# Part of each output projection moved into the attention stage before it, with the partial sum kept in DRAM

## The edit

The last head's attention stage also multiplies the first K tiles of the output projection (three in layer 0, two in layer 1) with heads that were finished earlier. It does so in 16 pieces of 128 tokens by 512 channels, all through one PSUM bank. Each piece is added on VectorE to alpha*x, held in two slots of a buffer of the stage; a finished tile of 128 tokens goes to a DRAM scratch and the next tile of x is loaded into its slot. The output stage multiplies the remaining K tiles and adds the scratch in place of alpha*x. The heads of one K tile more are split ahead, and the splits of the projection weights run in GpSimd's idle places of the last two heads.

```diff
+class Partial:
...
+    def load(self, sp, n):
+        if 2 <= n < self.ahead + 2:
+            sp.wait_ge(self.heads_low, n - 1)
+        elif n >= 2:
+            sp.wait_ge(self.part_out[n % 2], 16 * ((n - 2 - self.ahead) // 2 + 1))
+        src, k = (self.OT, n) if n < self.ahead else (self.x, n - self.ahead)
+        sp.dma_start(self.raw[:, n % 2], src[k * P:(k + 1) * P, :]).then_inc(self.part_in[n % 2], 16)
+    def store(self, sp, t):
+        slot = (self.ahead + t) % 2
+        sp.wait_ge(self.part_added, 2 * t + 2)
+        sp.dma_start(self.x_part[t * P:(t + 1) * P, :], self.raw[:, slot]).then_inc(self.part_out[slot], 16)
...
+    def high(self, act, k):
+        act.wait_ge(self.part_in[k % 2], 16 * (k // 2 + 1))
+        self.nc.scalar.activation(self.XTh[:, k], self.raw[:, k % 2], ACT.Copy).then_inc(self.heads_high, 1)
+    def low(self, pool, k):
+        pool.wait_ge(self.heads_high, k + 1)
+        self.nc.gpsimd.tensor_tensor(out=self.XTl[:, k], in0=self.raw[:, k % 2], in1=self.XTh[:, k].bitcast(F32),
+                                     op=ALU.subtract).then_inc(self.heads_low, 1)
+    def product(self, pe, r):
+        t, half = r // 2, r % 2
+        if r:
+            pe.wait_ge(self.part_added, r)
+        for k in range(self.tiles):
+            for n, (o, w) in enumerate(((self.XTh, self.wh), (self.XTh, self.wl), (self.XTl, self.wh))):
...
+        last.then_inc(self.part_done, 1)
+    def add(self, dve, r):
...
+        if r % 2 == 0:
+            dve.wait_ge(self.part_in[n % 2], 16 * (n // 2 + 1))
+        dve.wait_ge(self.part_done, r + 1)
+        self.nc.vector.scalar_tensor_tensor(out=at, in0=at, scalar=self.alpha, in1=self.out[:], op0=ALU.mult,
+                                            op1=ALU.add).then_inc(self.part_added, 1)
```

```diff
             store_table(1)
-            head(H - 1, False, False, False)
-            sp.wait_ge(w_low, 3 * H)
+            sp.wait_ge(stack_low, 4 * H)
...
+            part.load(sp, 0)
+            part.load(sp, 1)
+            store(H - 2, 2)
+            for n in range(2, part.ahead + 2):
+                part.load(sp, n)
+            store(H - 2, 3)
+            part.store(sp, 0)
+            part.load(sp, part.ahead + 2)
+            store(H - 1, 0)
+            for t in range(1, 3):
+                part.store(sp, t)
+                part.load(sp, part.ahead + t + 2)
+            store(H - 1, 1)
+            sp.wait_ge(w_low, 3 * H + 3)
             prefetch.start(sp)
+            for t in range(3, 5):
+                part.store(sp, t)
+                part.load(sp, part.ahead + t + 2)
             store(H - 1, 2)
+            part.store(sp, 5)
+            part.load(sp, part.ahead + 7)
+            part.store(sp, 6)
             store(H - 1, 3)
+            part.store(sp, 7)
             prefetch.wait(sp)
+            part.stored(sp)
...
+                    if last and t < BEGIN:
+                        for k in PART_LOW[t]:          # [[0], [1, 2], [3]]
+                            part.low(pool, k)
...
+                    if last and t >= BEGIN:
+                        part.product(pe, 2 * (t - BEGIN))
...
+                    if last and t >= BEGIN:
+                        part.product(pe, 2 * (t - BEGIN) + 1)
...
             square_sum(4 * H - 2)
+            part.product(pe, SHOWN)
+            turn_map(H - 1, QT - 1)
+            part.product(pe, SHOWN + 1)
+            part.product(pe, SHOWN + 2)
             spread_rms(4 * H - 2)
-            turn_map(H - 1, QT - 1)
             weigh(H - 1, 3)
+            part.product(pe, SHOWN + 3)
+            part.product(pe, SHOWN + 4)
             square_sum(4 * H - 1)
+            part.product(pe, SHOWN + 5)
             spread_rms(4 * H - 1)
...
+                    if last and t < BEGIN:
+                        for k in PART_HIGH[t]:         # [[0, 1], [2], [3]]
+                            part.high(act, k)
...
             mean_square(4 * H - 2)
             combine(QT * H - 1, 1)
+            part.add(dve, SHOWN)
+            take_map(H - 1, QT - 1)
+            part.add(dve, SHOWN + 1)
+            part.add(dve, SHOWN + 2)
             finish_o(H - 1, 2)
-            take_map(H - 1, QT - 1)
+            part.add(dve, SHOWN + 3)
+            part.add(dve, SHOWN + 4)
             mean_square(4 * H - 1)
+            part.add(dve, SHOWN + 5)
             finish_o(H - 1, 3)
```

Layer 1 places a product in each step from step 6 on, and its last six behind the head. The output stage starts at K tile FILL (3 and 2):

```diff
-            for k in range(KT):
-                pe.wait_ge(w_low, k + 1)
-                pe.wait_ge(o_low, k + 1)
+            for k in range(FILL, KT):
+                pe.wait_ge(w_low, k - FILL + 1)
+                if k > FILL:
+                    pe.wait_ge(o_low, k - FILL)
                 for t in range(FIRST):
                     products(t, k)
...
-                nc.vector.scalar_tensor_tensor(out=X[:, t], in0=X[:, t], scalar=alpha, in1=sums[t], op0=ALU.mult,
-                                               op1=ALU.add).then_inc(summed, 1)
+                nc.vector.tensor_tensor(out=X[:, t], in0=sums[t], in1=X[:, t], op=ALU.add).then_inc(summed, 1)
```

More of the change, by code:

```diff
@@ L73, in wait, with __init__, stored @@
         eng.wait_ge(self.done, 16 * len(self.tiles))
-def diff_attention_stage(nc, x, w_qkv, lam_vec, subln_g, rpb, Z, OT, XTh, XTl, ident, S, lambda_init, shared_raw, next_tiles):
+class Partial:
+    def __init__(self, nc, m, raw, w_o, OT, x, x_part, XTh, XTl, wh, wl, out, alpha, tiles):
+        self.nc, self.raw, self.w_o, self.OT, self.x, self.x_part = nc, raw, w_o, OT, x, x_part
+        self.XTh, self.XTl, self.wh, self.wl, self.out, self.alpha = XTh, XTl, wh, wl, out, alpha
+        self.tiles = tiles
+        self.ahead = tiles + 1
+        self.part_in = [m.sem(f"part_in{b}") for b in range(2)]
+        self.part_out = [m.sem(f"part_out{b}") for b in range(2)]
+        self.heads_high, self.heads_low = m.sem("heads_high"), m.sem("heads_low")
+        self.part_done, self.part_added = m.sem("part_done"), m.sem("part_added")
+    def load(self, sp, n):
[9 more added lines that the diff above has]
+        sp.dma_start(self.x_part[t * P:(t + 1) * P, :], self.raw[:, slot]).then_inc(self.part_out[slot], 16)
+    def stored(self, sp):
+        TT = self.x.shape[0] // P
+        for b in range(2):
+            sp.wait_ge(self.part_out[b], 16 * (TT // 2))
+    def high(self, act, k):
[11 more added lines that the diff above has]
+            for n, (o, w) in enumerate(((self.XTh, self.wh), (self.XTh, self.wl), (self.XTl, self.wh))):
+                wide = w[:, k].rearrange("p k n -> p (k n)")
+                last = self.nc.tensor.matmul(self.out[:], o[:, k, t * P:(t + 1) * P], wide[:, half * BANK:(half + 1) * BANK],
+                                             start=(k == 0 and n == 0), stop=(k == self.tiles - 1 and n == 2))
+        last.then_inc(self.part_done, 1)
+    def add(self, dve, r):
+        n = self.ahead + r // 2
+        at = self.raw[:, n % 2, (r % 2) * BANK:(r % 2 + 1) * BANK]
+        if r % 2 == 0:
[3 more added lines that the diff above has]
+                                            op1=ALU.add).then_inc(self.part_added, 1)
@@ L87, in diff_attention_stage @@
+def diff_attention_stage(nc, x, w_qkv, lam_vec, subln_g, rpb, Z, OT, XTh, XTl, ident, S, lambda_init, shared_raw, next_tiles, w_o, x_part,
+                         alpha, FILL):
     D = w_qkv.shape[0]
@@ L149, in diff_attention_stage @@
         ORDER = [0, 2, 1, 3, 4, 5]
+        part = Partial(nc, m, raw, w_o, OT, x, x_part, XTh, XTl, wh, wl, pa, alpha, FILL)
+        BEGIN = 3
+        SHOWN = 2 * (QT - BEGIN)
         ident_zero, ident_ready = m.sem("ident_zero"), m.sem("ident_ready")
@@ L323, in _ @@
                 head(h, False, True, True)
-            head(H - 2, False, False, True)
-            head(H - 1, False, False, False, True)
+            head(H - 2, False, True, True)
+            head(H - 1, False, False, True, True)
             scale_map(QT * H - 1, 1)
@@ L413, in head @@
                         spread_rms(4 * h + t // 2 - 2)
+                    if last and t == BEGIN:
+                        pe.wait_ge(w_low, 3 * H + 3)
+                        pe.wait_ge(part.heads_low, part.tiles)
+                    if last and t >= BEGIN:
+                        part.product(pe, 2 * (t - BEGIN))
                     if t == 2:
@@ L651, in head @@
                         take_map(h - 1, t + QT - 2)
+                    if last and t > BEGIN:
+                        part.add(dve, 2 * (t - BEGIN) - 1)
                     if t >= 5 and t % 2 == 1:
@@ L667, in head @@
                         combine(n - 1, (t - 1) % 2)
+                    if last and t >= BEGIN:
+                        part.add(dve, 2 * (t - BEGIN))
                     if t == 2:
@@ L837, in _ @@
         def _(sp):
-            for k in range(KT):
[L839 to L843, removed]
+            for n in range(KT - FILL):
+                k = FILL + n
+                if n >= 2:
+                    sp.wait_ge(w_low, n - 1)
```

(100 more changed lines are left out.)

43 lines of the change are left out of this document (30 added, 13 removed).

## The program it belongs to

```python
for i in range(DEPTH):                       # DEPTH = 2
    if i % 2 == 0:
        mix = diff_attention(x, ...)         # ends in o.reshape(B, S, H * 2 * dh) @ w_o
    else:
        mix = neighborhood_attention(x, ...) # ends in o @ w_o + b_o
    x = layer_norm(alpha * x + mix, ln_g[i, 0], ln_b[i, 0])
    ff = conv_ffn(x, ...)
    x = layer_norm(alpha * x + ff, ln_g[i, 1], ln_b[i, 1])
```

## The kernel as it stood

| what | value |
|---|---|
| profiled execution, its time | 2958.86 us |
| its span in the trace | 2957.0 us |
| TensorE busy | 2765.8 us, 94% |
| VectorE, ScalarE, GpSimd busy | 56%, 34%, 42% |
| mean granted TensorE clock | 0.974 |
| last head of layer 0, to the end of its stage | about 590 to 682 us |
| output stage of layer 0 | 682 to 795 us |
| last head of layer 1 | about 2036 to 2095 us |
| output stage of layer 1 | about 2096 to 2216 us |
| VectorE, 128x512 sum with PSUM (L1282) | 685 ns |

### One profiled run, no edit

The page is one execution under the profiler, slowest core; times in us unless marked ns, Lnnn a source line. Parts: engine busy times, 40 slices in busy tenths (PEclk is TensorE's granted clock), DMA queues, the critical chain, the costliest instruction groups (busy, mean ns, idle before and its releaser), DMA issues. The chain is left out here.

```text
span 2957.0 us, 36441 instructions
## 1 busy us (share of the span) xinstructions
PE 2765.8 (94%) x13387; PEld 2303.7 (78%) x13387; DVE 1648.9 (56%) x2106; ACT 992.9 (34%) x1402; POOL 1229.6 (42%) x890
## 2 busy tenths in 40 slices
PE   7999999968899999999979999998789999999998
PEld 6788888856788888888867887787668888888886
DVE  3667666663564444445473677767575444444447
ACT  3554455542231212221233555555423111212222
POOL 2444444333563333333344555554357223333335
PEclk9999999988999999999989999999899999999999
DMA  3000001225111111111121221111502111111111
GB/s 116 26 29 21 29 28 42 56 58 189 45 43 50 50 50 50 46 46 50 50 79 43 56 50 45 46 42 22 194 20 87 43 43 49 50 50 50 47 46 72
DMA packets 212649, 163.16 MB, mean 55 GB/s; under 512 B 34939, under 2 KB 194251, under 8 KB 212555
## 3 DMA queue, kind: packets, MB, share of 16 engines
q1 hardware_dynamic: 212411, 161.38, 18.5%
q10 hardware_dynamic: 144, 0.52, 0.0%
HBM read 137.24 MB, written 24.64 MB: 55 GB/s over the span
## 5 line engine op out<-in xcount | busy, mean ns | idle before, releaser
L1131 PE MATMUL ff_ph<-XTh,WH 128*128 128x512 f32 x1408 | 549.7, 390 | 6.8 <-PEq L41 6.8
L1131 PE MATMUL ff_ph<-XTl,WH 128*128 128x512 f32 x1408 | 548.9, 390 | 0.0
L1131 PE MATMUL ff_ph<-XTh,WL 128*128 128x512 f32 x1408 | 548.7, 390 | 0.0
L1289 DVE SCALAR_TENSOR_TENSOR ff_C<-ff_H,ff_par,ff_C 128x1024 f32<-128x1024 f32 x88 | 206.3, 2344 | 548.2 <-ACT ff_C L1233 548.2
L1069 POOL TENSOR_SCALAR WH<-raw_weights 128x1024 fp32r<-128x1024 f32 x128 | 142.2, 1111 | 846.1 <-PE ff_ph L1131 489.3
L1071 POOL TENSOR_TENSOR WL<-raw_weights,WH 128x1024 fp32r<-128x1024 f32 x128 | 328.5, 2566 | 10.7
L1131 PEld LDWEIGHTS ff_ph<-XTh,WH 128*128 128x128 f32 x1408 | 265.1, 188 | 62.7 <-issue 7.6
L1131 PEld LDWEIGHTS ff_ph<-XTh,WL 128*128 128x128 f32 x1408 | 265.0, 188 | 55.3
L1131 PEld LDWEIGHTS ff_ph<-XTl,WH 128*128 128x128 f32 x1408 | 265.2, 188 | 54.8
L1229 ACT ACTIVATE ff_H<-ff_ph,ff_par 128x1024 f32<-128x1024 f32 x88 | 98.5, 1119 | 553.5 <-PE ff_ph L1131 553.5
L1282 DVE TENSOR_TENSOR X<-ff_po,X 128x512 f32<-128x512 f32 x288 | 191.7, 685 | 102.5 <-PE ff_po L1145 102.5
(11 more groups left out here) (224 smaller groups left out, 5994.5 us busy)
## 6 DMA issues: line engine op xcount, KB each, us to landing
raw_weights<-in_ffn_w_in SPq DMA_DIRECT2D x88, 512.0 KB, 3.8
raw_weights<-in_ffn_w_out SPq DMA_DIRECT2D x44, 512.0 KB, 3.6
raw_weights<-in_attn_w_qkv SPq DMA_DIRECT2D x24, 512.0 KB
raw_weights<-in_na_w_qkv SPq DMA_DIRECT2D x24, 512.0 KB, 4.2
wo_oraw<-heads_t SPq DMA_DIRECT2D x16, 512.0 KB, 4.7
rpb_rows<-da_rows SPq DMA_DIRECT2D x2, 3840.0 KB, 26.4
na_B<-rpb_rows SPq DMA_DIRECT2D x32, 224.0 KB, 4.2
da_E<-in_x SPq DMA_DIRECT2D x8, 512.0 KB, 6.2
```

Of the source, the lines that this page charges most:

```text
L1131: last = nc.tensor.matmul(out[:, at], wt[:, slot, k * P:(k + 1) * P], x[:, k, at], start=(k == 0 and n == 0), stop=(k == KT - 1 and n == 2))
L1289: nc.vector.scalar_tensor_tensor(out=c, in0=h[:, 0:S], scalar=tap[1], in1=c, op0=ALU.mult, op1=ALU.add).then_inc(conv_link, 1)
```

## Measured

Run time went up by 0.76%.

The changed kernel takes 2980.5 us (median of 4 runs, 2977.0 to 2984.6) against 2958.5 us (2957.6 to 2959.7) for the kernel before on the same chip. The ratio is 1.0076 with an interval of 1.0064 to 1.0088: 22 us slower, where 14 us faster was forecast. The profiled execution took 2980.12 us, its span is 2978.3 us and the mean granted TensorE clock 0.971.

A forecast was written before the change was run, and what follows sets the result against it. The prediction took TensorE to set the output stages' time, with the last heads' path running through the other engines. 59 us off the path less 45 us of cost gave 14 us faster, 2944 us, range 2924 to 2958 us.

The forecast's parts named there:

- 59 us taken off the path: Both layers: 54 us of products removed from the output stages, plus 5 us less at the two stage starts.
- 45 us of new cost: Last heads of both layers: charges for their starts, their middles and their ends, together 45 us.
- that TensorE sets the time in the output stages: Output stages: products run back to back, 0.227 us each; removing three and two K tiles saves 32.6 and 21.8 us.
- start of layer 0's last head: New head loads queue behind a table store taking 26.4 us to land; ScalarE and GpSimd wait about 10 us.
- middle of layer 0's last head: The product before each score and VectorE's addition cost about 1 us a query tile, 5 us in the layer.
- end of layer 0's last head: Two alpha*x slots' store and load, about 2 x 4.7 us, and the last 512 KB store cost 11 us.
- start and middle of layer 1's last head: Extra splits cost 4 us; products and VectorE additions cost about 1 us a query tile, 5 us.
- end of layer 1's last head: Slot store and load, and the last 512 KB store landing before the stage ends, cost 10 us.
- the two stage starts: Output stages' starts, both layers: 5 us less because the next tile's heads are also split ahead.
- the slots' round trip: Ends of the last heads: storing one alpha*x slot and loading its successor takes about 2 x 4.7 us.
- the strongest way to slower: Slot round trip gates all 8 query tiles of both layers, 4 us each: about 2987 us; slower overall 0.10.

## Review

### Why the prediction was wrong

The forecast was 14 us faster, from 59 us taken off the path and 45 us of new cost. Measured: 22 us slower. Of the 36 us between them, by the two traces, about 21 are missing gain, 6 are last heads that cost more than forecast, 2 are stage starts that gave less, and 6 are unchanged work that ran at a lower granted clock.

**The step that failed: that TensorE sets the time in the output stages, so that all 54 us of moved products come off the path.** This is the main cause: the two output stages got 33.3 us shorter (108.1 to 87.2 us and 112.2 to 99.8 us), not 54. Leaving these K tiles out of the kernel before, with nothing put in elsewhere, brought it from 2958.2 to 2924.3 us, 34 us. Each stage has two halves. In the first, up to VectorE's first addition, TensorE is busy for 42.38 of 42.40 us, and the products removed there (16.3 us in layer 0, 10.9 us in layer 1) came off in full, 17.0 and 11.3 us. In the second half the norms run beside the products, and it got only 3.9 and 1.0 us shorter. Leaving the K tiles out only there, in the kernel before, saved 3.7 us for 27.2 us of products.

What sets the second half of the changed kernel is a chain through the other engines: GpSimd's root and shift, ScalarE's scaling, TensorE's transposes, ScalarE's copy, VectorE's split and sums. ScalarE, which takes its operations in the order of the program, held a copy back from 752.73 us, when its transposes were done, to 762.70 us, because the scalings ahead of it waited for GpSimd. Putting the copy ahead of one of them, with no work changed, made the changed kernel 12.6 us faster (2967.9 us), and its two second halves are 8.6 us shorter. TensorE's products were the same and it was idle for 17.5 of the 61.8 us, so it is this chain and not TensorE that binds there. In the kernel before, the chain and TensorE were nearly equally long: TensorE was idle for only 9.8 of 65.7 us, and VectorE waited 6.82 us for the same copy. A line of the timeline before, and waits in this half before and after (us in total, times, longest):

```profile
757.44 1.23 DVE L801 TENSOR_TENSOR XTl<-wo_tp,XTh 128x1024 fp32r<-128x1024 f32 x1 [6.82 <-ACT XTh L796]
...
DVE XTl L801 <- ACT XTh L796: 11.5, 3, 6.8
PE wo_tp L791 <- DVE XTl L801: 6.2, 1, 6.2
...
PE wo_tp L916 <- DVE XTl L926: 11.4, 3, 6.6
```

TensorE's time that became free in layer 0 went mostly into waiting for VectorE's split of the transposes, 11.4 us where it was 6.2. The trace before could have priced this. In the second halves VectorE was busy for 46.1 and 53.9 us and waited another 11.5 and 11.6 us for ScalarE's copies: 57.6 of 65.7 us and 65.5 of 69.6 us. By this estimate, which leaves these waits as they were, shorter products could give back 8 and 4 us at most.

The prediction looked at six products that stand back to back. That they do, and that TensorE is busy for 85% of the stretch, doesn't say what happens when TensorE's work gets shorter; the work and the waits of the other engines do.

The Trainium skill, Perfetto Trace Analysis, section "Identifying the Most-Contended Engine", has TensorE's headroom judged by the share of its peak arithmetic or by the busy share of its weight loads, not by matmul busy time. In layer 0's second half before, weight loads are busy for 46.7 us and VectorE for 46.1 us: by that measure the two are level, which agrees with TensorE not being alone there.

**The costs: 45 us were forecast in the last heads, 51 us measured.** The changed attention stages with all eight K tiles still in the output stages took 3012.9 us, 54.8 more than before. By parts, from the traces of the kernel before and the changed one (the start runs to the first scores that follow the new head loads, the end from the last scores in layer 0 and from the end of the last step in layer 1; a stage start runs from the end of a head to the output stage's first product):

| part | forecast, us | measured, us |
|---|---|---|
| start of layer 0's last head | 10 | 12.2 |
| middle of layer 0's last head | 5 | 5.6 |
| end of layer 0's last head | 11 | 6.3 |
| start and middle of layer 1's last head | 4 + 5 | 12.0 |
| end of layer 1's last head | 10 | 15.2 |
| the two stage starts | -5 | -3.1 |

The heads cost 51.3 us, 24.1 in layer 0 where 26 were charged and 27.2 in layer 1 where 19 were. With the stage starts the parts sum to 48 us. In the kernel with all eight K tiles in the output stages the heads cost the same 51 us; its stage starts are 2.3 us longer than before instead of 3.1 us shorter, and it has nothing of the 6 us that the changed kernel loses in unchanged work.

**What held: the queue at the start of layer 0's last head.** New head loads behind the table store were charged 10 us. ScalarE waited 14.12 us for them and the next scores came 12.2 us later than before. With the table stores one head earlier the changed kernel took 2963.5 us, 17.0 us less; 13 us of that is in this head. The wait is the largest piece of layer 0's cost, but even without it the change is slower than the kernel before by 5 us.

**What was too low: layer 1's last head.** One microsecond a query tile, which is two steps there, was charged for the products and additions. A step went from 2.5 to 3.7 us in the mean, so a query tile took 2.5 us more. TensorE and VectorE in two such steps of the changed kernel, in its timeline (start us, us, instruction, and in brackets the idle time before it and what ended it):

```profile
2093.60 0.50 PE L125 MATMUL na_pa<-na_wh,XTh 128*128 128x512 f32 x1 [0.43 <-DVE na_raw L135]
2097.43 0.50 PE L125 MATMUL na_pa<-na_wh,XTh 128*128 128x512 f32 x1 [0.43 <-DVE na_raw L135]
...
2096.07 0.70 DVE L2027 CUSTOM_DVE_ANT_0 na_S<-na_S,na_BI 128x512 f32<-128x512 f32 x1 [0.28 <-PE na_S L1803]
2096.69 0.68 DVE L135 SCALAR_TENSOR_TENSOR na_raw<-na_raw,na_pa 128x512 f32<-128x512 f32 x1
```

And the stretches of six of its steps and of its end, first in the kernel before, whose first stretch holds about nine steps, then in the changed one (length, then PE, PEld, DVE, ACT, POOL busy, clock, DMA share, GB/s):

```profile
2064.80:2086.40 21.60, 15.89 (x98) 14.33 (x98) 16.79 (x46) 13.99 (x31) 6.56 (x11) 0.84 0.20 61
2086.40:2094.20 7.80, 4.86 (x26) 4.45 (x26) 5.96 (x13) 4.10 (x8) 1.38 (x2) 0.76 0.07 17
...
2084.60:2106.90 22.30, 19.72 (x116) 16.63 (x115) 15.02 (x36) 9.38 (x21) 4.16 (x6) 1.00 0.46 162
2106.90:2129.90 23.00, 15.44 (x77) 11.61 (x75) 11.08 (x20) 4.24 (x8) 0.69 (x1) 1.00 0.56 195
```

From one product's start to the next are 3.83 us, and it is a closed loop: the product, the scores behind it, VectorE's bias on the scores (2096.07), its addition to alpha*x (2096.69), which frees the one PSUM bank, and the next product 0.06 us after that. But the bank is the smaller part: TensorE waits for it for 0.43 us of the 3.83 and works for the other 3.4. It is busy for 19.7 of the 22.3 us (before, 15.9 of 21.6 us); the idle time that was to take the products was 5.7 us there, about two thirds of a microsecond a step, and the six products of a step take 6 x 0.23 = 1.4 us. They simply didn't fit.

**What was misplaced: the slots' round trip.** Storing a finished tile and loading the next one into its slot was charged most of the 21 us at the two ends, and such a round trip in every query tile was named as the strongest way to slower. The waits for x in a slot are 1.99 us in layer 0 and 2.35 and 2.44 us in layer 1, together 6.8 us, all behind the last scores. The ends do cost 21.5 us, so the sum was right by luck. What stands there is six pieces of 128 x 512 in each layer, with their products and additions through one PSUM bank, behind the last query tile, where no scores are left to hide them: in layer 1's end TensorE is busy for 15.4 of 23.0 us, before for 4.9 of 7.8 us. A forecast of slower by this way would have had the direction right for the wrong reason.

**What stays open.** In the profiled run of the changed kernel 6 of the 22 us lie in unchanged work at a lower granted clock. The three variants that keep its last heads lack about 4 of them (the neighbourhood stage up to its last head takes 485.5 to 485.7 us there, 489.4 us in the changed kernel, 485.2 us before). Whether the change sets that, or only this one execution, was not settled. A second PSUM bank for the products, and the two cures together, weren't tried.

### What to carry to other kernels

Before work is taken from the busiest engine of a stage, look in that stage for the wait that would end last without it: here VectorE's work of 46.1 us and its waits of 11.5 us for ScalarE's copies stood in the profile, and together they filled 57.6 of the 65.7 us in which TensorE was 85% busy. Split a stage where its limit changes and price each half by itself, and try the gain alone (leave the work out) ahead of finding a place for it. Idle time of an engine in the stage that takes the work is room only if the idle time of one step is as long as the product that goes into it, if the product is not in a loop with the same engines that set that stage's step, and if the loads that feed it don't stand behind a large store on the same queue.

### What the runs showed of the hardware that was not expected

**A VectorE operation with two inputs in SBUF and an addition on GpSimd hold each other up.** VectorE's gain operation (rows less their mean, times the norm's gain) and GpSimd's shift in the changed kernel's timeline, layer 0's second half:

```profile
747.17 1.28 DVE L880 SCALAR_TENSOR_TENSOR X<-X,wo_mv,wo_gb 128x1024 f32<-128x1024 f32 x1
749.99 1.74 DVE L880 SCALAR_TENSOR_TENSOR X<-X,wo_mv,wo_gb 128x1024 f32<-128x1024 f32 x1
754.40 2.54 DVE L880 SCALAR_TENSOR_TENSOR X<-X,wo_mv,wo_gb 128x1024 f32<-128x1024 f32 x1
...
747.37 3.28 POOL L909 TENSOR_TENSOR X<-X,wo_gb 128x1024 f32<-128x1024 f32 x1 [1.33 <-ACT X L904]
753.47 2.40 POOL L909 TENSOR_TENSOR X<-X,wo_gb 128x1024 f32<-128x1024 f32 x1 [1.32 <-ACT X L904]
```

The shift that begins inside a VectorE operation takes 3.28 us instead of 2.40; the gain operations that begin inside a shift take 1.74 and 2.54 us instead of 1.28, and both end 1.1 us after the shift does (750.65 to 751.73, 755.87 to 756.94). The Trainium skill, SBUF — State Buffer, section "SBUF: two separate sides", calls the port pair that the two engines share an exclusive lock, held for a whole instruction by whichever starts first, and names VectorE operations with two SBUF inputs among those that need it. These durations agree with one operation waiting out the other. Both operations are in the chain that sets the second half; what their meeting costs there was not measured by itself.

**Loads behind a large store land late, though they are small.** In the changed kernel the issue of the first 512 KB head load begins 8.9 us after that of the 3840 KB table store and takes 13.24 us by itself, and ScalarE starts on the data 20.3 us after the issue began (591.54 to 611.85); such loads take 4.9 us from issue to landing in the output stages of the same run. The Trainium skill, DMA: Bandwidth & Descriptors, section "Queues, rings and completion order", has each DMA engine take its descriptors in the order of the ring. The late landing agrees with that, and with the store one head earlier ScalarE's wait of 14.12 us is gone.

**TensorE's granted clock was lower where it had more idle time.** In the output stages' second halves its mean fell from 0.95 to 0.85 and from 0.92 to 0.83 of the 2.4 GHz level when products were taken out, while TensorE went from 55.9 to 44.3 us and from 56.2 to 50.0 us of work with longer idle times in between. With the same products but shorter waits, after ScalarE's copy was put ahead of a scaling, it was 0.91 and 0.88. In the last heads, where the products were put, it rose (0.78 to 0.85 in the stretch of layer 0 up to the output stage, with the products added and nothing taken away). The higher clock in the heads didn't shorten their path.
